# Moving the squaring of the MLP's hidden layer from ScalarE to VectorE, and one step later in VectorE's order

## The chip, the core and the metric

The kernel runs on one core of a Trainium2 chip. The metric is the device time in microseconds (us) of one execution, lower is better. Three executions of the kernel before took 1768.37 to 1771.72 us, with a median of 1769.95 us. TensorE (PE) multiplies matrices, VectorE (DVE), ScalarE (ACT) and GpSimd (POOL) work on tiles, and SyncE (SP) issues most of the DMAs. The engines run side by side, each in its own program order, and are held together by semaphores.

## The reference

Two layers (retention, chunked attention) and then a third block with several mixers, a cross attention and an MLP. The change touches the MLP alone, which is the last part of the program:

```
D_MODEL = 1024            # width of a token
D_FF = 4 * D_MODEL        # width of the hidden layer
SEQ = 512                 # tokens
...
h = rms_norm(x, norm_mlp)
y = square(relu(h @ mlp_w1))      # 512 x 4096
x = x + y @ mlp_w2                # 512 x 1024
```

All of it is in float32. Every matrix product is made of three products of rounded parts (high by high, low by high, high by low), so every operand has a "high" part (a copy rounded to fp32r) and a "low" part (the value minus its high).

## The kernel before

The MLP works in four quarters `q` of the hidden layer, 1024 hidden features each. One quarter has two halves on PE:

- **Eight input units** `j` = 0 to 7 (`in_block`, lines 2481 to 2483): 24 matmuls each, into the PSUM banks `acc[0]` and `acc[1]` by turns. A unit gives 128 hidden features of all 512 tokens. PE may start unit `j` when ACT has read unit `j-2` out of its bank (`y_relu`).
- **Seven products** `i` = 0 to 6 (`product_quarter`, `product_block`, lines 2509 to 2511): 24 matmuls each. The second matrix product is computed in the manner of Strassen and Winograd, with seven products of half size in place of eight. Their left operands are sums and differences of the squared units ("combos"), their right ones are sums and differences of blocks of `mlp_w2` (`block_sum`, line 725, half on POOL and half on DVE).

Between PE's unit and its use in a product, each unit goes through a chain over ACT and DVE:

1. ACT, `relu(q, j)`: relu of the PSUM bank into `ykeep` (units 0 to 3) or `ygroup[j % 2]` (units 4 to 7), line 1572, and then the square of it in place, line 1573.
2. DVE, `combos(q, j)`: one subtraction of 128x256 for units 0 to 3 (line 3384), three of them, each on the result of the one before, for units 4 to 7 (lines 3388 to 3390).
3. ACT, `combos_high(q, j)`: the high parts, 128x512 or 128x1280 elements, line 1579.
4. DVE, `combos_low(q, j)`: the low parts, same size, line 3395. Product 0 waits for those of units 0 to 3, product 1 for those of units 4 to 7. From unit 6 on, `relu(q, j)` waits for the low part of unit `j-2`, whose buffer it overwrites.

From unit 4 on the two engines also prepare the right operands: ACT `weights_high` (line 1585, right behind the relu step) and DVE `weights_low` (line 3401), 128x1024 elements each, and behind units 5 and 7 DVE does its half of a `block_sum`. POOL's half of the same sum waits for a `weights_low` of DVE. After unit 7 DVE goes on with the right operands of products 2 to 6 and with `add_product` (line 3417), which adds finished products into the output. Product 2 waits for the `add_product` of product 0 and for its own `weights_low`, product 3 for its own `weights_low`.

The order of each engine is the order in which the code is written; there is no planner. A helper `step` makes an instruction and lets the engine wait for its end.

Of the kernel before, what the change touches and what calls it, by code (L numbers as in the profile page):

```python
# [7 lines left out]
ALU = mybir.AluOpType  # L8
ACT = mybir.ActivationFunctionType
# [36 lines left out]
QUARTERS, IN_UNITS, PRODUCTS = 4, 8, 7  # L46
# [94 lines left out]
def build(nc, ins, out, known):  # L141

    ctx = ExitStack()
    with ctx:
# [3 lines left out]
        def sem(name):  # L148
            return ctx.enter_context(nc.semaphore(name))
# [41 lines left out]
        acc = [ctx.enter_context(nc.psum_tensor(f"acc{b}", [P, S], F32)) for b in range(2)]  # L191
# [21 lines left out]
        AC = Steps(sem("scalar_steps"), known.get("AC", {}))  # L213
        V = Steps(sem("vector_steps"), known.get("V", {}))
# [284 lines left out]
        def step(e, ins, steps, name=None):  # L499

            ins.then_inc(*steps.done(name))
            e.wait_ge(*steps.last())
# [7 lines left out]
        def roots(e, a, n, name):  # L510

            y, x, z = rs[:, 0, a:a + n], rs[:, 1, a:a + n], rs[:, 2, a:a + n]
            step(e, e.tensor_scalar(y.bitcast(I32), x.bitcast(I32), -0.5, RSQRT_MAGIC, ALU.mult, ALU.add), V)
            step(e, e.tensor_tensor(z, y, y, ALU.mult), V)
            step(e, e.scalar_tensor_tensor(out=z, in0=z, scalar=-RSQRT_K, in1=x, op0=ALU.mult, op1=ALU.mult), V)
            step(e, e.scalar_tensor_tensor(out=y, in0=z, scalar=RSQRT_K * RSQRT_C, in1=y, op0=ALU.add, op1=ALU.mult), V)
            step(e, e.tensor_tensor(z, y, y, ALU.mult), V)
            step(e, e.scalar_tensor_tensor(out=z, in0=z, scalar=1.0 / 0.375 ** 2, in1=x, op0=ALU.mult, op1=ALU.mult), V)
            step(e, e.scalar_tensor_tensor(out=z, in0=z, scalar=-10.0 / 3.0, in1=z, op0=ALU.add, op1=ALU.mult), V)
            step(e, e.scalar_tensor_tensor(out=y, in0=z, scalar=5.0, in1=y, op0=ALU.add, op1=ALU.mult), V, name)  # L520
# [181 lines left out]
        def y_pair(j):  # L702

            return ykeep[:, j, 0:3:2, :] if j < 4 else ygroup[j % 2][:, 0:2, :]
# [11 lines left out]
        def block_sum(e, steps, q, n, h):  # L716
            name, dst, a, b = SUMS[n]
            if n < 3:
                e.wait_ge(*V.at(f"w_lo{q}{n}{h}"))
            for x in (a, b):  # L720
                e.wait_ge(block_in[x], 16 * q + 16)
            e.wait_ge(*steps.last())
            for c in range(2):
                o, x, y = (block_half(m, h)[:, c * S:(c + 1) * S] for m in (dst, a, b))
                last = e.tensor_tensor(o, x, y, ALU.subtract)  # L725
            last.then_inc(*steps.done(f"{name}{q}{h}"))
# [250 lines left out]
        def _(e):  # L977
# [439 lines left out]
            for n in range(SLOTS + 2):  # L1417
# [20 lines left out]
                if 6 <= n < 10:  # L1438
                    j = n - 6
# [127 lines left out]
            def relu(q, j):  # L1567
                e.wait_ge(*PE.at(f"fi{q}{j}"))
                if q or j >= 6:
                    e.wait_ge(*V.at(f"y_lo{q if j >= 6 else q - 1}{j + 4 if j < 4 else j + 2 if j < 6 else j - 2}"))  # L1570
                o = y_pair(j)
                step(e, e.activation(o, acc[j % 2][:, :].rearrange("p (a n) -> p a n", a=2), ACT.Relu), AC, f"y_relu{q}{j}")
                e.activation(o, o, ACT.Square).then_inc(*AC.done(f"y_raw{q}{j}"))

            def combos_high(q, j):
                e.wait_ge(*V.at(f"y_sum{q}{j}"))
# [11 lines left out]
            for q in range(QUARTERS):  # L1588
                for j in range(IN_UNITS):
                    relu(q, j)  # L1590
                    if j >= 4:
                        weights_high(q, (j - 4) // 2, (j - 4) % 2)
                    if q == 0 and 1 <= j <= KT // 2:
                        token_out(2 * j - 2)
                        token_out(2 * j - 1)
                    combos_high(q, j)
                for i in range(PRODUCTS - 2):
                    for h in range(2):
                        weights_high(q, i + 2, h)
# [955 lines left out]
        def _(e):  # L2555
# [638 lines left out]
            for n in range(SLOTS + 2):  # L3194
# [29 lines left out]
                if 7 <= n < 11:  # L3224
                    j = n - 7
# [151 lines left out]
            for j in range(2, KT):  # L3377
                e.wait_ge(*AC.at(f"nfsq{j}"))
                step(e, e.tensor_tensor(dg[:, :], dg[:, :], fsq[:, j, :], ALU.add), V, "nfss" if j == KT - 1 else None)

            def combos(q, j):
                e.wait_ge(*AC.at(f"y_raw{q}{j}"))
                if j < 4:
                    e.tensor_tensor(ykeep[:, j, 1, :], ykeep[:, j, 0, :], ykeep[:, j, 2, :], ALU.subtract)\
                     .then_inc(*V.done(f"y_sum{q}{j}"))
                    return
                g = ygroup[j % 2]
                step(e, e.tensor_tensor(g[:, 2, :], ykeep[:, j - 4, 2, :], g[:, 1, :], ALU.add), V)
                step(e, e.tensor_tensor(g[:, 3, :], g[:, 2, :], ykeep[:, j - 4, 0, :], ALU.subtract), V)
                e.tensor_tensor(g[:, 4, :], g[:, 0, :], g[:, 3, :], ALU.subtract).then_inc(*V.done(f"y_sum{q}{j}"))  # L3390

            def combos_low(q, j):
                e.wait_ge(*AC.at(f"y_hi{q}{j}"))
                src, c, k = (ykeep[:, j, 0:2, :], slice(0, 2), j) if j < 4 else (ygroup[j % 2][:, :, :], slice(2, 7), j - 4)
                e.tensor_tensor(ycl[:, c, k, :], src, ych[:, c, k, :].bitcast(F32), ALU.subtract)\  # L3395
                 .then_inc(*V.done(f"y_lo{q}{j}"))

            def weights_low(q, i, h):
                s = product_slot(q, i, h)
                e.wait_ge(*AC.at(f"w_hi{q}{i}{h}"))  # L3400
                e.tensor_tensor(flat(wl[:, s, :, :]), block_half(PRODUCT[i][1], h), flat(wh[:, s, :, :]).bitcast(F32),  # L3401
                                ALU.subtract).then_inc(*V.done(f"w_lo{q}{i}{h}"))

            def add_product(q, i):
                last_of_all = q == QUARTERS - 1 and i == PRODUCTS - 1
                for n, (chain, r, c, sign) in enumerate(READS[i]):
                    for t in range(2):
                        e.wait_ge(*PE.at(f"last{t}" if last_of_all else f"fp{q}{i}1"))
                        if q == 0 and i == 0:
                            e.wait_ge(*AC.at(f"x_tokens{KT - 1}"))  # L3410
                        x, tt = token_tile(2 * r + t, c), 2 * r + t
                        f = rs[:, 0, tt:tt + 1] if sign > 0 else fneg[:, tt:tt + 1]
                        mark = f"x_add{q}{i}{n if len(READS[i]) > 1 else ''}{t}"
                        if n == len(READS[i]) - 1 and t == 1 and not last_of_all:
                            mark = f"x_read{q}{i}"
                        e.wait_ge(*V.last())
                        e.scalar_tensor_tensor(out=x, in0=CHAIN[chain][t][:, :].rearrange("p (k n) -> p k n", k=4),
                                               scalar=f, in1=x, op0=ALU.mult, op1=ALU.add).then_inc(*V.done(mark))

            for q in range(QUARTERS):  # L3420
                for j in range(IN_UNITS):
                    combos(q, j)
                    if j >= 4:
                        weights_low(q, (j - 4) // 2, (j - 4) % 2)
                    combos_low(q, j)
                    if j >= 5 and j % 2:
                        block_sum(e, V, q, (j - 5) // 2, 1)
                    if q == 0 and j == 2:
                        e.wait_ge(*PE.at("nfcols"))
                        step(e, e.tensor_scalar(rs[:, 1, 0:NT], st[:, 0:NT], 1.0 / D, EPS, ALU.mult, ALU.add), V)  # L3430
                        roots(e, 0, NT, None)
                        step(e, e.tensor_tensor(rs[:, 0, 0:NT], rs[:, 0, 0:NT], rs[:, 0, 0:NT], ALU.mult), V, "nfroot")
                        step(e, e.tensor_scalar(fneg[:, :], rs[:, 0, 0:NT], -1.0, None, ALU.mult), V)
                for i in range(PRODUCTS):
                    if i + 2 < PRODUCTS:
                        weights_low(q, i + 2, 0)
                    add_product(q, i)
                    if i + 2 < PRODUCTS:
                        weights_low(q, i + 2, 1)
                    if i < 2:  # L3440
                        block_sum(e, V, q, i + 2, 1)
# [102 lines left out]
```

## Time and profile before

| | before |
|---|---|
| median of three runs | 1769.95 us |
| the profiled execution | 1769.95 us |
| its span (first to last instruction) | 1768.1 us |
| PE busy | 1731.3 us, 98% of the span |
| DVE busy | 1082.8 us, 61% |
| POOL busy | 1022.8 us, 58% |
| ACT busy | 561.0 us, 32% |

The span is what the trace covers; 1.85 us of the measured time lie around it. The MLP takes the last 343 us or so. Times in the rows below are counted from the start of the span. Buffer numbers are left out of names: `mlp_kept` is `ykeep`, `mlp_group` is `ygroup`, `mlp_high` and `mlp_low` are the high and low parts of the combos, `mlp_blocks` are the blocks of `mlp_w2`, `wh` and `wl` are the high and low parts of the right operands, and `acc`, `ob`, `sc`, `st` and `bc` are PSUM banks.

### The profile page before, as it was taken

To read this page: it belongs to the slowest core of one execution; us is meant where nothing else is said; L and a number is where in the kernel's file an instruction comes from. 1 tells how busy PE (TensorE), PEld (TensorE's weight loads), DVE (VectorE), ACT (ScalarE), POOL (GpSimd) and SP (SyncE) were. 2 spreads that over 40 slices of the span, in tenths; PEclk is the share of its full clock that TensorE was granted. 3 is DMA by queue.
4 is the path that set the end of the run, shared out by engine and by line. 5 is a ranking of instruction groups with operands and counts; after the bars stand their busy time and mean duration, and the time that the engine had idled before them with its cause. 6 is when DMAs were issued, how large, how long until landed. Compare 5 with 4: busy or idle time off the path is not lost.

```text
span 1768.1 us, 25531 instructions
## 1 busy us (share of the span) xinstructions
PE 1731.3 (98%) x9082; PEld 1447.2 (82%) x9082; DVE 1082.8 (61%) x1690; ACT 561.0 (32%) x1050; POOL 1022.8 (58%) x780
## 2 busy tenths in 40 slices
PE   6999999999999999999999999998999999999998
PEld 3888888888888888888888877887788887878787
DVE  4755637376455455545553498798556479594958
ACT  3221221211222232222321126654433435243343
POOL 3657555689855445444656666977126483737362
PEclk9999999999999999999999999999999999999999
DMA  9523232285432232222322432211022152514211
GB/s 349 180 81 97 79 89 77 83 304 178 143 88 84 66 94 83 81 75 79 94 77 84 107 89 60 60 37 37 13 84 84 55 173 85 153 68 123 96 48 48
DMA packets 258925, 176.13 MB, mean 100 GB/s; under 512 B 5856, under 2 KB 241184, under 8 KB 257568
## 3 DMA queue, kind: packets, MB, share of 16 engines
q1 hardware_dynamic: 251776, 151.01, 28.6%
q10 hardware_dynamic: 7072, 24.07, 3.8%
q8 instruction: 51, 0.84, 0.2%
q14 instruction: 26, 0.21, 0.0%
HBM read 172.31 MB, written 2.62 MB: 99 GB/s over the span
## 4 chain that ended last, share of the span: by engine, by line
PE 87%; DVE 9%; ACT 2%; SPq 1%; issue 1%; DMA 0%; ACTq 0%; DVEq 0%
PE acc L425 13%; PE acc L427 13%; PE acc L426 13%; PE acc L2482 2%; PE acc L2483 2%; PE acc L2481 2%; PE sc L1815 2%; PE acc L473 2%; PE acc L474 2%; PE acc L475 2%; DVE mlp_blocks L725 1%; DVE mlp_low L3395 1%; PE acc L455 1%; PE acc L457 1%; PE acc L456 1%; PE sc L1720 1%
## 5 line engine op out<-in xcount | busy, mean ns | idle before, releaser
L873 POOL TENSOR_SCALAR wh<-raw 128x1024 fp32r<-128x1024 f32 (+1 forms) x168 | 194.0, 1155 | 491.8 <-PE acc L427 139.1
L876 POOL TENSOR_TENSOR wl<-raw,wh 128x512 fp32r<-128x512 f32 x328 | 456.1, 1411 | 14.0
L425 PE MATMUL acc<-hh,wh 128*128 128x512 f32 x672 | 275.3, 410 | 0.2 <-ACT att_q L1134 0.2
L427 PE MATMUL acc<-hh,wl 128*128 128x512 f32 x672 | 263.6, 392 | 0.0
L426 PE MATMUL acc<-hl,wh 128*128 128x512 f32 x672 | 263.1, 392 | 0.0
L425 PEld LDWEIGHTS acc<-hh,wh 128*128 128x128 f32 x672 | 126.9, 189 | 29.1 <-POOL wl L876 1.7
L427 PEld LDWEIGHTS acc<-hh,wl 128*128 128x128 f32 x672 | 127.0, 189 | 27.9
L426 PEld LDWEIGHTS acc<-hl,wh 128*128 128x128 f32 x672 | 127.3, 189 | 27.3 <-issue 2.4
L725 POOL TENSOR_TENSOR mlp_blocks<-mlp_blocks 128x512 f32<-128x512 f32 x32 | 55.3, 1749 | 81.0 <-DVE wl L3401 80.1
L2481 PE MATMUL acc<-hh,wh 128*128 128x512 f32 x256 | 99.9, 390 | 0.0
L2483 PE MATMUL acc<-hh,wl 128*128 128x512 f32 x256 | 99.6, 389 | 0.0
L2482 PE MATMUL acc<-hl,wh 128*128 128x512 f32 x256 | 99.6, 389 | 0.0
L425 PE MATMUL acc<-Yh,wh 128*128 128x512 f32 x240 | 94.9, 395 | 0.0
L427 PE MATMUL acc<-Yh,wl 128*128 128x512 f32 x240 | 93.5, 389 | 0.0
L426 PE MATMUL acc<-Yl,wh 128*128 128x512 f32 x240 | 93.4, 389 | 0.0
L966 POOL TENSOR_TENSOR wl<-raw,wh 128x512 fp32r<-128x512 f32 x64 | 91.3, 1447 | 2.7
L900 POOL TENSOR_TENSOR wl<-raw,wh 128x512 fp32r<-128x512 f32 x56 | 76.2, 1378 | 2.0
L1585 ACT ACTIVATE wh<-mlp_blocks 128x1024 fp32r<-128x1024 f32 x56 | 58.3, 1054 | 58.3 <-DVE mlp_blocks L725 21.8
L473 PE MATMUL acc<-wh,hh 128*128 128x256 f32 x256 | 74.3, 290 | 0.0
L475 PE MATMUL acc<-wh,hl 128*128 128x256 f32 x256 | 72.4, 283 | 0.0
L474 PE MATMUL acc<-wl,hh 128*128 128x256 f32 x256 | 72.4, 283 | 0.0
L3401 DVE TENSOR_TENSOR wl<-mlp_blocks,wh 128x1024 fp32r<-128x1024 f32 x56 | 71.4, 1286 | 0.0
(620 smaller groups left out, 4261.3 us busy)
## 6 DMA issues: line engine op xcount, KB each, us to landing
raw<-in_att_w_in SPq DMA_DIRECT2D x64, 512.0 KB, 3.9
raw<-in_ret_w_in SPq DMA_DIRECT2D x48, 512.0 KB, 3.8
raw<-in_mlp_w SPq DMA_DIRECT2D x32, 512.0 KB, 3.9
mlp_blocks<-in_mlp_w SPq DMA_DIRECT2D x16, 1024.0 KB, 4.9
ada_w<-in_ada_w ACTq DMA_DIRECT2D x8, 1536.0 KB, 7.1
raw<-in_w_in SPq DMA_DIRECT2D x23, 512.0 KB, 3.6
ada_w<-in_ada_w SPq DMA_DIRECT2D x16, 512.0 KB, 9.3
raw<-in_ret_w_out SPq DMA_DIRECT2D x16, 512.0 KB, 3.6
```

What stands on the lines that cost most here:

```text
L425: e.matmul(bank[:, :], wh[:, s, k, :], rhs_high(k), start=(start and k == 0), stop=False)
L426: e.matmul(bank[:, :], wh[:, s, k, :], rhs_low(k), start=False, stop=False)
L427: last = e.matmul(bank[:, :], wl[:, s, k, :], rhs_high(k), start=False, stop=(stop and k == k1 - 1))
L473: e.matmul(o, h, wh[:, s:s + 2, k, :], start=(k == 0), stop=False)
L474: e.matmul(o, h, wl[:, s:s + 2, k, :], start=False, stop=False)
L475: last = e.matmul(o, l, wh[:, s:s + 2, k, :], start=False, stop=(k == KT - 1))
L873: e.tensor_scalar(wh[:, s, 0:k1, :], raw[:, s, 0:k1, :], 1.0, 1.0, ALU.mult, ALU.mult).then_inc(high_done, 1)
L876: low = e.tensor_tensor(wl[:, s, k0:k0 + KT // 2, :], raw[:, s, k0:k0 + KT // 2, :], wh[:, s, k0:k0 + KT // 2, :].bitcast(F32), ALU.subtract)
L966: low = e.tensor_tensor(wl[:, s, k0:k0 + KT // 2, :], x[:, k0:k0 + KT // 2, :], wh[:, s, k0:k0 + KT // 2, :].bitcast(F32), ALU.subtract)
L2481: e.matmul(bank[:, :], wh[:, s, k, :], hh[:, k, :], start=(k == 0), stop=False)
L2482: e.matmul(bank[:, :], wh[:, s, k, :], hl[:, k, :], start=False, stop=False)
L2483: last = e.matmul(bank[:, :], wl[:, s, k, :], hh[:, k, :], start=False, stop=(k == KT - 1))
```

## The change

ACT's square (line 1573) goes, and with it ACT's wait between the relu and the square. A new function `squared` on DVE multiplies the relu's result by itself, in place. DVE's order within a unit is new: the square, `weights_low` of this unit, `combos_low` of the unit before, and then `combos` of this unit. The low part of unit 7 comes behind the loop over units.

```
             def relu(q, j):
                 e.wait_ge(*PE.at(f"fi{q}{j}"))
...
-                o = y_pair(j)
-                step(e, e.activation(o, acc[j % 2][:, :].rearrange("p (a n) -> p a n", a=2), ACT.Relu), AC, f"y_relu{q}{j}")
-                e.activation(o, o, ACT.Square).then_inc(*AC.done(f"y_raw{q}{j}"))
+                e.activation(y_pair(j), acc[j % 2][:, :].rearrange("p (a n) -> p a n", a=2), ACT.Relu)\
+                 .then_inc(*AC.done(f"y_relu{q}{j}"))
...
+            def squared(q, j):
+                o = y_pair(j)
+                e.wait_ge(*AC.at(f"y_relu{q}{j}"))
+                e.tensor_tensor(o, o, o, ALU.mult).then_inc(*V.done(f"y_raw{q}{j}"))
+
             def combos(q, j):
-                e.wait_ge(*AC.at(f"y_raw{q}{j}"))
+                e.wait_ge(*V.at(f"y_raw{q}{j}"))
...
             for q in range(QUARTERS):
                 for j in range(IN_UNITS):
-                    combos(q, j)
+                    squared(q, j)
                     if j >= 4:
                         weights_low(q, (j - 4) // 2, (j - 4) % 2)
-                    combos_low(q, j)
+                    if j:
+                        combos_low(q, j - 1)
+                    combos(q, j)
                     if j >= 5 and j % 2:
                         block_sum(e, V, q, (j - 5) // 2, 1)
...
+                combos_low(q, IN_UNITS - 1)
                 for i in range(PRODUCTS):
```

DVE's program before, units 5 and the start of 6 of a quarter (`mlp_group` is the buffer of units 5 and 7, `mlp_group_163` that of units 4 and 6; three combos, the low part of the right operand, the low part of the unit, DVE's half of a block sum):

```order
L3388 TENSOR_TENSOR mlp_group<-mlp_kept,mlp_group 128x256
L3389 TENSOR_TENSOR mlp_group<-mlp_group,mlp_kept 128x256
L3390 TENSOR_TENSOR mlp_group<-mlp_group 128x256
L3401 TENSOR_TENSOR wl<-mlp_blocks,wh 128x1024
L3395 TENSOR_TENSOR mlp_low<-mlp_group,mlp_high 128x5x256
L725 TENSOR_TENSOR mlp_blocks<-mlp_blocks 128x512 x2
L3388 TENSOR_TENSOR mlp_group_163<-mlp_kept,mlp_group_163 128x256
```

DVE's program in the changed kernel at the same place:

```order
L3383 TENSOR_TENSOR mlp_group<-mlp_group 128x512
L3405 TENSOR_TENSOR wl<-mlp_blocks,wh 128x1024
L3399 TENSOR_TENSOR mlp_low<-mlp_group_163,mlp_high 128x5x256
L3392 TENSOR_TENSOR mlp_group<-mlp_kept,mlp_group 128x256
L3393 TENSOR_TENSOR mlp_group<-mlp_group,mlp_kept 128x256
L3394 TENSOR_TENSOR mlp_group<-mlp_group 128x256
L725 TENSOR_TENSOR mlp_blocks<-mlp_blocks 128x512 x2
L3383 TENSOR_TENSOR mlp_group_163<-mlp_group_163 128x512
```

The three combos stood first in the unit and now stand last but for the block sum, behind the square, the right operand's low part and the low part of the other group buffer.

ACT's program before, unit 5 and the start of 6:

```order
L1572 ACTIVATE mlp_group<-acc 128x512
L1573 ACTIVATE mlp_group<-mlp_group 128x512
L1585 ACTIVATE wh<-mlp_blocks 128x1024
L1579 ACTIVATE mlp_high<-mlp_group 128x5x256
L1572 ACTIVATE mlp_group_163<-acc 128x512
```

ACT's program in the changed kernel at the same place:

```order
L1571 ACTIVATE mlp_group<-acc 128x512
L1584 ACTIVATE wh<-mlp_blocks 128x1024
L1578 ACTIVATE mlp_high<-mlp_group 128x5x256
L1571 ACTIVATE mlp_group_163<-acc 128x512
```

On ACT only the square is gone: the relu of unit 6 still stands behind the high part of unit 5. The orders of PE, POOL and SP are as before.

## Rows read from the trace of the kernel before

**Rows 1.** Windows: one period, from product 3 to the next quarter's product 3.

```profile
core 0: us, PE busy (x) PEld busy (x) DVE busy (x) ACT busy (x) POOL busy (x), PEclk, DMA share, GB/s
1575.24:1658.94 83.70, 82.25 (x360) 67.33 (x361) 59.34 (x63) 31.58 (x39) 44.37 (x32) 1.00 0.32 101
```

**Rows 2.** Waits of PE, 1450 to 1768 us (us in total, times, longest us).

```profile
PE st L2509 <- DVE wl L3401: 3.4, 4, 0.9
PE ob L2509 <- DVE xT L3417: 2.1, 4, 0.6
```

**Rows 3.** Waits of ACT, 1420 to 1768 us.

```profile
ACT mlp_high L1579 <- DVE mlp_group L3390: 18.9, 15, 2.1
```

**Rows 4.** DVE's timeline, units 5 to 7 of the second quarter (start, duration).

```profile
1551.08 1.49 DVE L3395 TENSOR_TENSOR mlp_low<-mlp_group,mlp_high 128x1280 fp32r<-128x1280 f32 x1 [0.21 <-ACT mlp_high L1579]
1552.71 1.29 DVE L725 TENSOR_TENSOR mlp_blocks<-mlp_blocks 128x512 f32<-128x512 f32 x2
1553.92 0.42 DVE L3388 TENSOR_TENSOR mlp_group<-mlp_kept,mlp_group 128x256 f32<-128x256 f32 x1
...
1554.83 0.43 DVE L3390 TENSOR_TENSOR mlp_group<-mlp_group 128x256 f32<-128x256 f32 x1
...
1556.60 2.51 DVE L3395 TENSOR_TENSOR mlp_low<-mlp_group,mlp_high 128x1280 fp32r<-128x1280 f32 x1 [0.20 <-ACT mlp_high L1579]
1559.03 1.52 DVE L3388 TENSOR_TENSOR mlp_group<-mlp_kept,mlp_group 128x256 f32<-128x256 f32 x1
...
1565.65 1.22 DVE L3401 TENSOR_TENSOR wl<-mlp_blocks,wh 128x1024 fp32r<-128x1024 f32 x1
```

**Rows 5.** POOL's timeline around the same units.

```profile
1556.47 3.79 POOL L725 TENSOR_TENSOR mlp_blocks<-mlp_blocks 128x512 f32<-128x512 f32 x2 [7.93 <-DVE wl L3401]
1566.95 2.54 POOL L725 TENSOR_TENSOR mlp_blocks<-mlp_blocks 128x512 f32<-128x512 f32 x2 [6.68 <-DVE wl L3401]
```

**Rows 6.** ACT's timeline, units 4 and 5 of the second quarter.

```profile
1540.89 0.60 ACT L1572 ACTIVATE mlp_group<-acc 128x512 f32<-128x512 f32 x1 [1.94 <-PE acc L2483]
1541.52 0.63 ACT L1573 ACTIVATE mlp_group<-mlp_group 128x512 f32<-128x512 f32 x1
1542.06 1.05 ACT L1585 ACTIVATE wh<-mlp_blocks 128x1024 fp32r<-128x1024 f32 x1
1543.57 1.27 ACT L1579 ACTIVATE mlp_high<-mlp_group 128x1280 fp32r<-128x1280 f32 x1 [0.46 <-DVE mlp_group L3390]
1546.33 0.60 ACT L1572 ACTIVATE mlp_group<-acc 128x512 f32<-128x512 f32 x1 [1.49 <-PE acc L2483]
```

**Rows 7.** Line 725: durations of all its instructions (ns, least, median, most).

```profile
L725 DVE TENSOR_TENSOR mlp_blocks<-mlp_blocks x32: 684/692/1777, 1469.0 to 1746.1; 128x512 f32<-128x512 f32 x32
```

**Rows 8.** PE's timeline: product 1's last matmul, the first ones of products 2 and 3.

```profile
1567.67 0.39 PE L2511 MATMUL sc<-wl,mlp_high 128*128 128x512 f32 x1
1568.63 0.50 PE L2509 MATMUL ob<-wh,mlp_high 128*128 128x512 f32 x1 [0.57 <-DVE xT L3417]
...
1575.24 0.47 PE L2509 MATMUL st<-wh,mlp_high 128*128 128x512 f32 x1 [0.87 <-DVE wl L3401]
```

**Rows 9.** First quarter: DVE's last step of the token scales, then unit 3; ACT's relu 4.

```profile
1456.00 0.17 DVE L3433 TENSOR_SCALAR mlp_minus<-rs 128x4 f32<-128x4 f32 x1
1456.20 0.42 DVE L3384 TENSOR_TENSOR mlp_kept<-mlp_kept 128x256 f32<-128x256 f32 x1
...
1457.20 0.58 ACT L1572 ACTIVATE mlp_group<-acc 128x512 f32<-128x512 f32 x1
```

**Rows 10.** PE's timeline behind the longest idle time that follows its first matmul.

```profile
28.99 0.77 PE L1647 MATMUL acc<-hh,wh 128*128 128x512 f32 x1 [2.99 <-DVE hl L2614]
...
30.41 0.63 PE L1647 MATMUL acc<-hh,wh 128*128 128x512 f32 x1
30.84 0.63 PE L1648 MATMUL acc<-hl,wh 128*128 128x512 f32 x1
```

**Rows 11.** Windows: the same stretch, columns as in rows 1.

```profile
28.00:30.00 2.00, 1.01 (x3) 0.84 (x4) 2.00 (x3) 0.80 (x2) 0.30 (x1) 0.50 1.10 366
```

## The prediction

> **What bounds the kernel now.** I read the windows over whole periods of a quarter first, then who waits for whom, then the timelines of DVE, ACT and POOL over one quarter. The windows show a quarter that takes 83.70 us with PE busy 82.25 us of it at a granted clock of 1.00, DVE busy 59.34 us and ACT 31.58 us [rows 1]. PE's units stand 5.44 us apart (ACT's relus 4 and 5 start at 1540.89 and 1546.33 [rows 6]), so 15 blocks of PE need 81.6 us, and some 2.1 us of a quarter are lost. The waits name the places: product 2 waits for the add of product 0 and product 3 for the low part of its right operand [rows 2]; on the timeline these are the steps 1567.67 to 1568.63 and then 1575.24 [rows 8]. Both are released by DVE. So PE is the bound nearly everywhere, but from unit 5 to product 3 DVE's own list already ends last: in that stretch DVE has idle gaps of only 0.2 us or so [rows 4], while its busy share of 71% over the quarter looks harmless. One number is enough to follow a quarter. The low part of product 2's right operand starts on DVE at 1565.65 [rows 4], 24.76 us after the start of relu 4 at 1540.89 [rows 6]. Everything behind it (two adds, the block sum, the next low parts) hangs on it back to back until product 3 starts. If that instruction starts X later against relu 4, products 2 and 3 start X later, and nothing gives it back, since PE has no other slack in the quarter. The time is then the sum of four X.
>
> **The change, part by part.** Removed: ACT's square, 0.63 us a unit [rows 6]. ACT is idle before every relu in those rows, and its high parts wait for DVE's third combo for 18.9 us in total [rows 3], so ACT's load bounds nothing. Added: a DVE multiplication of 128x512, all in SBUF, in each unit. The trace of before has no square on DVE; the nearest row is another two-operand instruction of 128x512, median 692 ns [rows 7]. Its bounds are 0.42 us (the 128x256 one, rows 4) and 1.78 us (the longest of rows 7). I take 0.69. The hand-over from relu to the first combo is no shorter by it: 0.69 us in place of 0.63.
>
> Moved: the combos, which stood first in the unit, now stand behind the right operand's low part and the low part of the previous unit. That is the main term. In before, DVE made the combos, and while ACT made their high part (1.27 us) DVE made the right operand's low part (1.22 us); the two lay side by side. Now, when DVE has finished the combos of unit j it has at most a block sum left before it waits for relu j+1, and ACT's relu j+1 stands in ACT's order behind the high part of unit j. Once DVE runs late, the two engines work by turns. One turn, from relu to relu, from rows 4, 6 and 7:
> - relu 0.60, and behind it, overlapped by 0.09, ACT's high part of the right operand, 1.05: it ends at 1.56. DVE's square (0.63 to 1.32) lies beside it.
> - DVE's low part of the right operand, 1.60 to 2.82.
> - the low part of unit j-1, 1.49, started 0.08 before the end: to 4.23.
> - three combos, 1553.92 to 1555.26, that is 1.34, less 0.08: to 5.5.
> - ACT's high part, 0.04 later, 1.27: to 6.8; the next relu starts at 6.75.
>
> So a turn is 6.75 us against PE's 5.44. DVE's half block sum (1.29) lies beside ACT's high part and costs nothing in unit 5. To this comes POOL. Its half block sum starts with the end of a DVE low part (after the first and the third of them) and slows the DVE instructions that follow: 2.51 in place of 1.49, and 1.52 in place of 0.42, together 2.1 us for one POOL pair [rows 4, 5]. In units 4 and 6 this falls on the turn. I take 2.1 us; the bounds are 0 and the pair's own undisturbed 2.54 us [rows 5].
>
> By the Trainium skill, page "SBUF — State Buffer", section "Who interferes with whom", a VectorE instruction with two SBUF inputs and a GpSimd instruction that reads SBUF shut each other out for a whole instruction. Rows 4 and 5 agree in kind. By that rule three short combos, each waiting for the one before, would let POOL in twice at full length, 2.54 us a pair, and the sum below would be 8 x 0.4 = 3.5 us larger.
>
> The walk, counted from relu 4:
> - unit 4: its previous unit is a small one, low part 0.69 in place of 1.49, so 5.95 + 2.1 = 8.05 to relu 5 (PE's own time would allow 5.44).
> - unit 5: 6.75, relu 6 at 14.8.
> - unit 6: 6.75 + 2.1, relu 7 at 23.65.
> - unit 7: combos end at 23.65 + 5.5 = 29.15, the block sum adds 1.2, the low part of unit 7 (now alone behind the loop, its high part hidden by the block sum) 1.4: product 2's low part starts at 31.75.
>
> X = 31.75 - 24.76 = 7.0 us. On PE it shows inside product 1 first: product 1 starts at 1562.45 (5.44 before 1567.9) and is through its first half at 1565.2, but the low part of unit 6 ends at 1540.89 + 23.65 + 4.23 = 1568.8, a stop of some 3.6 us, and that of unit 7 at about 1572.7, a second one of 2.5. These are parts of the 7.0, not more.
>
> Units 0 to 3 have turns of relu 0.60, square 0.69, low part 0.69, one combo 0.42, high part 0.63 with hand-overs of 0.04: 3.1 us. Even with 2 us of POOL on top that is inside 5.44, so they cost nothing in quarters 1 to 3. PE's banks hold too: unit 7 needs relu 5 at 1551.8, which ends at about 1549.6. In quarter 0 the token scales, a chain of small DVE steps, end at 1456.2, and unit 3's combo follows at once [rows 9]. Now the square of unit 3 and the low part of unit 2 stand between (0.69 + 0.69 less an overlap), relu 4 starts not at 1457.20 but about 1.5 later, and since ACT and DVE go by turns from there on, this is kept: 8.5.
>
> Sum: 8.5 + 3 x 7.0 = 29.5 us. The profiled execution has a span of 1768.1 and 1769.95 us with what lies around it, which is also the median of the runs. 1769.95 + 29.5 = 1799.5 us. With POOL's cost at its bounds, 0 and 2.54 for eight pairs, it would be 1782.7 and 1802.9; with the square at its bounds, which only counts where it outlasts the right operand's high part beside it (0.24 us of cover), at most 0.85 more per unit of 4 to 7, so 13 more, and nothing less.
>
> **The rivals.**
> - *PE's clock falls in the new stops (slower still).* Behind an idle time of 2.99 us PE ran 128x512 matmuls 0.43 us apart at a granted clock of 0.50, that is 1.2 GHz of 2.4 [rows 10, 11], against 5.44 / 24 = 0.23 in the MLP. The new stop inside product 1 is 3.6 us. By the Trainium skill, page "TensorE: Matmul & The Clock Gate", section "Part 1: The HAM clock gate", an array that has idled goes on at the half clock and has to be busy for a while before it is back. For it: rows 10 and 11. Against it: in those rows the work ahead of the idle time was thin (one-column matmuls), and here it is dense on both sides; and what runs slow in the second half of product 1 still waits for DVE. Price: up to 24 matmuls of product 2 at 0.20 us more, 4.8, less about 1.1 us that product 2 has before product 3 may start: up to 3.7 a quarter, say 2: 1808, at most 1814.
> - *Only DVE's added instructions count, ACT's part of the turn stays hidden.* It needs DVE to run ahead of ACT again after unit 4. For it: DVE has some 24 us idle in a quarter [rows 1]. Against it: that idle time lies in units 0 to 3, not here. Price: four squares at 0.61 after overlap, 2.4 a quarter: 1780.
> - *No difference.* The low parts could have slack that I misread. Against it: the margin is negative already [rows 2]. Time 1770.
> - *Faster.* DVE's list is the bound, and its waits for ACT's high part (0.2 us a unit, and about as much before unit 5's combos [rows 4]) go, because each low part now comes a unit later. If ACT's high part and relu lay wholly inside DVE's work, so that only these gaps counted and the square ran beside the wait that was there for ACT's, each quarter would gain about 0.85 us: 1766.5. It decides from the point at which DVE's list for a unit, without waits, is longer than ACT's turn; with 4.0 us of DVE between combos and next relu in before and at most 1.3 now, it isn't.
>
> **How the numbers follow.** Forecast 0.72, with a range of its own of 1791 to 1806 from the price of POOL; clock 0.12; added instructions alone 0.08; no difference 0.04; faster 0.04. The range 1789 to 1811 leaves out the last three and the upper edge of the second, under 0.2 together. A difference of 0.2% is 3.5 us, about what a measurement of this kernel can tell from none. Faster by more 0.03, within 0.05, slower by more 0.92.
>
> **What would show it.** In the profile after: periods of about 90.7 us between the first matmuls of product 3; PE waits in `product_block` for DVE's low parts of the group (`mlp_low`), in each product 1, of 3 to 4 and 2 to 3 us; ACT's relus 5, 6 and 7 standing 8.1, 6.8 and 8.9 us apart (4 to 5, 5 to 6, 6 to 7) in place of 5.44; ACT's relus no longer waiting for PE there, DVE's squares waiting for relus; the DVE square at 0.69 us; POOL's waits for `wl` longer. Wrong if relus 5 to 7 keep 5.44 us, or if PE still waits only at products 2 and 3 for under 1 us; the clock rival is right if the granted clock in a quarter's window is below 0.98.

## The result, and the profile after

| | before | after |
|---|---|---|
| median | 1769.16 us (4 runs) | 1799.32 us (4 runs) |
| the profiled execution | 1769.95 us | 1800.41 us |
| its span | 1768.1 us | 1798.6 us |
| DVE busy | 1082.8 us, 61% | 1116.3 us, 62% |
| ACT busy | 561.0 us, 32% | 538.4 us, 30% |
| PE busy | 1731.3 us, 98% | 1742.8 us, 97% |

The ratio of after to before is 1.0167 with a 95% interval of 1.0149 to 1.0184. The forecast was 1799.5 us in a range of 1789 to 1811.

The windows of the changed kernel, from product 3 of one quarter to product 3 of the next, answer to [rows 1] (the columns are those of rows 1):

```profile
1501.54:1591.90 90.36, 84.08 (x360) 67.93 (x360) 68.36 (x70) 25.84 (x31) 45.81 (x32) 0.98 0.30 93
```

A quarter takes 90.4 us where it took 83.7. PE's busy time rose by under 2 us: the rest is waiting. ACT's busy time fell by 5.7 us and DVE's rose by 9.0. Who PE waits for from 1450 us on answers to [rows 2]:

```profile
PE sc L2508 <- DVE mlp_low L3399: 19.2, 8, 4.3
PE ob L2508 <- DVE xT L3421: 2.4, 2, 1.2
PE st L2508 <- DVE wl L3405: 2.2, 4, 0.8
```

The first row is new: eight waits, two in each product 1, for the low parts of the group. The second and third are the old places. ACT's timeline of the second quarter, units 4 to 7, answers to [rows 6]:

```profile
1550.87 0.60 ACT L1571 ACTIVATE mlp_group<-acc 128x512 f32<-128x512 f32 x1
1551.36 1.05 ACT L1584 ACTIVATE wh<-mlp_blocks 128x1024 fp32r<-128x1024 f32 x1
1557.63 1.27 ACT L1578 ACTIVATE mlp_high<-mlp_group 128x1280 fp32r<-128x1280 f32 x1 [5.22 <-DVE mlp_group L3394]
1558.81 0.58 ACT L1571 ACTIVATE mlp_group<-acc 128x512 f32<-128x512 f32 x1
...
1565.47 0.58 ACT L1571 ACTIVATE mlp_group<-acc 128x512 f32<-128x512 f32 x1
...
1574.19 0.58 ACT L1571 ACTIVATE mlp_group<-acc 128x512 f32<-128x512 f32 x1
```

No relu waits for PE any more. Each stands right behind the high part of the unit before, and that one waits 5.22 us for DVE's third combo. The relus are 7.94, 6.66 and 8.72 us apart. DVE's timeline of the same units answers to [rows 4], POOL's to [rows 5]:

```profile
1552.45 1.23 DVE L3405 TENSOR_TENSOR wl<-mlp_blocks,wh 128x1024 fp32r<-128x1024 f32 x1 [0.26 <-ACT wh L1584]
1553.59 0.68 DVE L3399 TENSOR_TENSOR mlp_low<-mlp_kept,mlp_high 128x512 fp32r<-128x512 f32 x1
1554.19 1.52 DVE L3392 TENSOR_TENSOR mlp_group<-mlp_kept,mlp_group 128x256 f32<-128x256 f32 x1
1555.74 1.40 DVE L3393 TENSOR_TENSOR mlp_group<-mlp_group,mlp_kept 128x256 f32<-128x256 f32 x1
1557.18 0.42 DVE L3394 TENSOR_TENSOR mlp_group<-mlp_group 128x256 f32<-128x256 f32 x1
1559.42 0.69 DVE L3383 TENSOR_TENSOR mlp_group<-mlp_group 128x512 f32<-128x512 f32 x1 [1.82 <-ACT mlp_group L1571]
...
1582.37 1.22 DVE L3405 TENSOR_TENSOR wl<-mlp_blocks,wh 128x1024 fp32r<-128x1024 f32 x1
```

```profile
1553.75 3.11 POOL L725 TENSOR_TENSOR mlp_blocks<-mlp_blocks 128x512 f32<-128x512 f32 x2 [3.77 <-DVE wl L3405]
```

DVE idles 1.82 us before the square of unit 5: the time of ACT's high part and relu. So one engine idles while the other works, in both directions. The low part of product 2's right operand starts at 1582.37, that is 31.50 us after relu 4, against 24.76 before.

Executions already differ ahead of the MLP, where the kernels are the same. The first relu of the MLP on ACT, in the kernel before and then in the changed one:

```profile
1435.35 0.60 ACT L1572 ACTIVATE mlp_kept<-acc 128x512 f32<-128x512 f32 x1 [7.55 <-PE acc L2483]
```

```profile
1436.62 0.60 ACT L1571 ACTIVATE mlp_kept<-acc 128x512 f32<-128x512 f32 x1 [7.54 <-PE acc L2482]
```

So I compare the MLP by the span less the start of relu 0, in one profiled execution of each kernel: 332.75 us before, 361.98 after, a difference of 29.2. The table has it for all kernels, each from one profile and good to 0.1 us, as the spans are printed. Relu 0 itself stood anywhere from 1432.5 to 1439.2 us in their profiles, though nothing ahead of it differs. Each ratio is to the kernel before run beside it on the same chip, with medians of 1771.09 us for e1 to e4, 1770.43 for e5 to e8 and 1770.03 for e9 and e10. One execution each of e5 (9905.54 us) and e10 (6153.10 us) stood far above all others, and the ratios are taken without them, the medians with them. e4 and e8 leave out part of the block sums.

| kernel | median, us | ratio to before, 95% interval | MLP against before, us |
|---|---|---|---|
| after | 1799.32 | 1.0167 (1.0149 to 1.0184) | +29.2 |
| e1 square alone | 1781.31 | 1.0053 (1.0036 to 1.0070) | +11.6 |
| e2 order alone | 1807.41 | 1.0209 (1.0192 to 1.0227) | +37.7 |
| e3 relu ahead | 1777.94 | 1.0035 (1.0024 to 1.0047) | +7.9 |
| e4 short POOL sums | 1784.01 | 1.0072 (1.0055 to 1.0089) | +14.4 |
| e5 after again | 1799.36 | 1.0165 (1.0152 to 1.0178) | +29.4 |
| e6 PE kept busy | 1800.56 | 1.0168 (1.0155 to 1.0181) | +29.4 |
| e7 scales later | 1796.44 | 1.0149 (1.0134 to 1.0163) | +28.0 |
| e8 before, short POOL sums | 1763.21 | 0.9961 (0.9948 to 0.9973) | -6.1 |
| e9 before, sums on DVE | 1764.90 | 0.9967 (0.9954 to 0.9980) | -4.7 |
| e10 relu ahead, sums on DVE | 1774.40 | 1.0023 (1.0015 to 1.0032) | +4.1 |

### The profile page after: what moved, and what is told of

It reads as the page before. It is cut to its first block, busy times and chain, and to the rows that moved or that the text cites. A ratio compares the mean times of both kernels' runs of the same rounds, so it can differ in the third digit from the quotient of the medians.

```text
span 1798.6 us, 25531 instructions
## 1 busy us (share of the span) xinstructions
PE 1742.8 (97%) x9082; PEld 1452.8 (81%) x9082; DVE 1116.3 (62%) x1722; ACT 538.4 (30%) x1018; POOL 1025.0 (57%) x780
## 4 chain that ended last, share of the span: by engine, by line
PE 81%; DVE 14%; ACT 2%; issue 2%; SPq 1%; DMA 1%; ACTq 0%; DVEq 0%
PE acc L425 12%; PE acc L427 12%; PE acc L426 12%; DVE wl L3405 2%; PE sc L1814 2%; PE acc L473 2%; PE acc L474 2%; PE acc L475 2%; DVE mlp_low L3399 2%; PE acc L2481 2%; PE acc L2482 2%; PE acc L2480 2%; SPq L749 1%; PE acc L455 1%; PE acc L456 1%
## 5 line engine op out<-in xcount | busy, mean ns | idle before, releaser
L1584 ACT ACTIVATE wh<-mlp_blocks 128x1024 fp32r<-128x1024 f32 x56 | 57.8, 1053 | 53.3 <-PE sc L2510 13.7
```

## The experiments

The theory: DVE and ACT work by turns, because DVE makes the combos last in a unit and ACT's next relu stands behind the high part of those combos. Rivals: the added load on DVE is the cost wherever it stands, or PE's half clock behind its stops is a good part of it.

**The two halves of the change alone.** e1 has the square on DVE and DVE's old order:

```
                     squared(q, j)
+                    combos(q, j)
                     if j >= 4:
                         weights_low(q, (j - 4) // 2, (j - 4) % 2)
-                    if j:
-                        combos_low(q, j - 1)
-                    combos(q, j)
+                    combos_low(q, j)
...
-                combos_low(q, IN_UNITS - 1)
```

> The square is on VectorE, but VectorE's order within a unit is the old one (square, combos, right operand's low part, low part of this unit). Theory 'turns' (VectorE and ScalarE work by turns because the combos stand last in the unit and the next relu behind the high part): ScalarE's high part lies beside VectorE's right-operand low part again, so only VectorE's four added squares of a quarter count, some 2.2 us a quarter, together 7 to 10 us: 1777 to 1780 us. Rival 'load' (the added VectorE instruction and what it meets on the shared port is the cost, wherever it stands): 1799, as the changed kernel.

Measured: 1781.31 us, ratio 1.0053. That is 1.3 us above the upper end; its MLP part is 11.6 us over before, by one profile, and its median 10.2. 'load' with its 1799 falls. PE's waits are back at the old places, only longer:

```profile
PE ob L2508 <- DVE xT L3421: 10.6, 4, 2.7
PE st L2508 <- DVE wl L3405: 1.7, 2, 0.8
PE sc L2508 <- DVE wl L3405: 0.6, 1, 0.6
```

e2 has the square on ACT, as before, and DVE's new order:

```
                 for j in range(IN_UNITS):
-                    combos(q, j)
                     if j >= 4:
                         weights_low(q, (j - 4) // 2, (j - 4) % 2)
-                    combos_low(q, j)
+                    if j:
+                        combos_low(q, j - 1)
+                    combos(q, j)
...
+                combos_low(q, IN_UNITS - 1)
```

> The square stays on ScalarE, VectorE has the new order alone. Theory 'turns': a turn is relu 0.60 + square 0.63, ScalarE's high part of the right operand to 2.2, VectorE's low part to 3.45, low part of the unit before to 4.85, combos to 6.1, high part to 7.4: 0.65 us longer than in the changed kernel, so each quarter about 2.7 us worse than it: 1808 to 1812 us. Rival 'load': VectorE has nothing added, so 1770, at most 1775.

Measured: 1807.41 us, ratio 1.0209: the order alone costs more than the whole change. ACT's relus 4 to 7 of the second quarter:

```profile
1547.59 0.60 ACT L1572 ACTIVATE mlp_group<-acc 128x512 f32<-128x512 f32 x1 [1.95 <-PE acc L2483]
...
1556.20 0.58 ACT L1572 ACTIVATE mlp_group<-acc 128x512 f32<-128x512 f32 x1
...
1563.52 0.58 ACT L1572 ACTIVATE mlp_group<-acc 128x512 f32<-128x512 f32 x1
...
1572.90 0.58 ACT L1572 ACTIVATE mlp_group<-acc 128x512 f32<-128x512 f32 x1
```

They are 8.61, 7.32 and 9.38 us apart, each 0.66 more than in the changed kernel. That is ACT's square, which now stands in the turn ahead of the right operand's high part. In the changed kernel DVE's square lies beside that high part. So the two halves don't add: with the old order the square on DVE costs 10 to 12 us, with the new order it saves 8.

**The turn broken up.** e3 changes one thing in the changed kernel: ACT's order. Nothing is removed.

```
                 for j in range(IN_UNITS):
-                    relu(q, j)
-                    if j >= 4:
-                        weights_high(q, (j - 4) // 2, (j - 4) % 2)
+                    if j < 5:
+                        relu(q, j)
+                    if j == 4:
+                        weights_high(q, 0, 0)
...
+                    if 4 <= j < IN_UNITS - 1:
+                        relu(q, j + 1)
+                        weights_high(q, (j - 3) // 2, (j - 3) % 2)
                     combos_high(q, j)
```

> The changed kernel, with one thing changed on ScalarE: from unit 4 on, relu of unit j+1 and the high part of its right operand stand ahead of the high part of unit j. Nothing is removed from any engine. Theory 'turns': VectorE's square and right-operand low part no longer wait for ScalarE's high part of the unit before, so 20 to 23 us of the 30 come back: 1776 to 1779 us. Rival 'load': 1799. Rival 'clock' (part of the loss is PE's half clock behind its stops): cannot be told apart here, the stops go too.

Measured: 1777.94 us, ratio 1.0035. Of the 29.2 us in the MLP 21.3 came back. This is the experiment that settles the mechanism, since DVE's list is as in the changed kernel, and in units 4 to 7 so are the durations of its instructions. ACT's timeline, and then the start of unit 5 on DVE:

```profile
1550.96 0.60 ACT L1571 ACTIVATE mlp_group<-acc 128x512 f32<-128x512 f32 x1 [3.89 <-PE acc L2486]
1551.45 1.05 ACT L1584 ACTIVATE wh<-mlp_blocks 128x1024 fp32r<-128x1024 f32 x1
1552.40 1.27 ACT L1578 ACTIVATE mlp_high<-mlp_group 128x1280 fp32r<-128x1280 f32 x1
1556.40 0.60 ACT L1571 ACTIVATE mlp_group<-acc 128x512 f32<-128x512 f32 x1 [2.73 <-PE acc L2486]
```

```profile
1551.83 0.42 DVE L3398 TENSOR_TENSOR mlp_group<-mlp_group 128x256 f32<-128x256 f32 x1
1552.17 0.69 DVE L3387 TENSOR_TENSOR mlp_group<-mlp_group 128x512 f32<-128x512 f32 x1
```

The relus wait for PE again and stand 5.44 us apart in the last three quarters, and DVE has no gap left before the squares of units 5 to 7.

**POOL's part.** e4 is the changed kernel, e8 the kernel before, both with this edit:

```
             for c in range(2):
-                o, x, y = (block_half(m, h)[:, c * S:(c + 1) * S] for m in (dst, a, b))
+                n1 = 16 if h == 0 and n < 2 else S
+                o, x, y = (block_half(m, h)[:, c * S:c * S + n1] for m in (dst, a, b))
```

> The changed kernel with GpSimd's halves of the first two block sums (those that run beside units 4 to 7) cut from 512 to 16 columns an instruction; this part of the sums is left out. Theory 'turns': what remains is the turn without contention, 2.46 us less for each of two GpSimd pairs a quarter by the changed kernel's trace (1.10 + 0.98 on two combos and what the low part adds): 1779 to 1782 us. If contention falls elsewhere anyway or only the order counts: above 1790.

Measured: 1784.01 us, ratio 1.0072, 2 us above the upper end. The MLP part fell by 14.8 us, where 20 had been put. My expectation took 2.46 us a pair; the rows of the changed kernel above had shown 1.52 and 1.40 in place of 0.42 and 0.42, that is 2.08, and nothing on the low part. Four quarters with two pairs of 2.08 are 16.6. On the relus this came out: those of units 5 and 7 stand 5.90 and 6.68 us behind the ones before, 2.04 less each than in the changed kernel, 16.3 in all. Most of what is still missing, 1.4 us, was lost on PE, in the first quarter. The windows of product 2 in the first and second quarter of e4 (the granted clock is the last value but two):

```profile
1489.84:1497.78 7.94, 7.94 (x24) 6.35 (x25) 7.60 (x6) 3.07 (x3) 4.46 (x3) 0.68 0.01 2
1577.35:1583.94 6.59, 5.74 (x25) 4.46 (x25) 6.35 (x5) 2.32 (x3) 4.58 (x3) 1.00 0.00 0
```

In the first of them PE has no idle time left: it ran at a granted clock of 0.68, and product 3 had to wait for PE and not for DVE. That contention stands on the turn is confirmed, its size is the smaller one.

> The kernel before with GpSimd's halves of the first two block sums cut from 512 to 16 columns an instruction; this part of the sums is left out. By the turns theory with contention of 2.1 us a pair, VectorE's list is short enough for PE to be the bound: the loss of 2.1 us a quarter goes, 1762 to 1765 us. If PE's two waits a quarter had another cause: 1769 or more.

Measured: 1763.21 us, ratio 0.9961. From 1450 us on PE waits for nobody in this profile. So before the change, too, it was the contention with POOL that pushed DVE's list past PE.

**PE's clock.** e5 is the changed kernel again, as the reference for e6 and e7.

> The changed kernel once more, beside the next two on the same chip, as their reference: 1797 to 1801 us, 1.6 to 1.8% over the kernel before.

It gave 1799.36 us, as the first time. e6 gives PE work in its stop:

```
                 for h in range(2):
+                    if i == 1 and h == 1:
+                        e.wait_ge(*product_free(q, 3))
+                        for n in range(14):
+                            e.matmul(st[:, :], hh[:, 0, 0:P], hh[:, 0, :], start=True, stop=True, skip_group_check=True)
                     e.wait_ge(*V.at(f"w_lo{q}{i}{h}"))
```

> The changed kernel with 14 further matmuls of 128x512 (3.2 us at the full clock, results not used) that PE makes in its stop in the middle of product 1, so that it doesn't idle there for 3 to 4 us. Theory 'covered' (the half clock behind the stop falls on matmuls that wait for VectorE anyway): the granted clock of a quarter returns to 0.99 or more, and the time moves by less than 2 us against the changed kernel. Rival 'clock': 4 to 14 us faster than the changed kernel.

Measured: 1800.56 us, ratio 1.0168 against 1.0165; the MLP part is equal within 0.1 us. The clock itself did fall in the changed kernel. PE's timeline there, second quarter, in the middle of product 1:

```profile
1574.92 0.39 PE L2510 MATMUL sc<-wl,mlp_high 128*128 128x512 f32 x1
1578.52 0.77 PE L2508 MATMUL sc<-wh,mlp_high 128*128 128x512 f32 x1 [3.21 <-DVE mlp_low L3399]
1579.09 0.63 PE L2509 MATMUL sc<-wh,mlp_low 128*128 128x512 f32 x1
1579.51 0.63 PE L2510 MATMUL sc<-wl,mlp_high 128*128 128x512 f32 x1
...
1582.51 0.50 PE L2508 MATMUL sc<-wh,mlp_high 128*128 128x512 f32 x1 [1.09 <-DVE mlp_low L3399]
```

Its windows, the changed kernel's and then e6's:

```profile
1578.00:1580.00 2.00, 1.48 (x4) 1.22 (x5) 1.80 (x5) 0.34 (x1) 0.00 (x0) 0.54 0.00 0
...
1570.00:1590.00 20.00, 14.52 (x56) 10.80 (x55) 17.31 (x18) 6.93 (x7) 8.39 (x6) 0.91 0.00 0
```

```profile
1570.00:1590.00 20.00, 16.05 (x68) 12.01 (x66) 17.34 (x18) 7.68 (x8) 7.06 (x5) 1.00 0.00 1
```

Behind a stop of 3.21 us six matmuls ran 0.43 us apart, and then PE still waited 1.09 us for the next low part. In e6 the granted clock of the same stretch is 1.00, and nothing is gained. e6 did not undo every fall: over the 20 us around product 1 it shows 0.91, 1.00, 0.91 and 1.00 in the four quarters, where the changed kernel shows 0.74, 0.91, 0.86 (over 25 us) and 0.91. So the expected 0.99 or more came only in the second and the fourth quarter. Half of the falls gone and the others shorter, with no gain: from product 3 of the first quarter to that of the second e6, with a granted clock of 1.00, took 90.44 us, and the changed kernel, with 0.98, 90.41. In the changed kernel the fallen clock was real and as good as free.

It is free only as long as DVE is later than the slow matmuls. In e4's first quarter it cost 1.4 us (above). In e1 product 2 took 7.20 and 7.04 us in the first two quarters, at a granted clock of 0.76 and 0.77, against 6.57 at 1.00 in the other two, about 1 us together. In e5 it reached product 3 once, for under 0.2 us.

**The first quarter's excess.** e7 is the changed kernel with the token scales moved:

```
-                    if q == 0 and j == 2:
+                    if q == 0 and j == 4:
                         e.wait_ge(*PE.at("nfcols"))
```

> The changed kernel with the chain of 11 small VectorE steps for the token scales (first quarter only) moved from behind the combos of unit 2 to behind those of unit 4, where VectorE waits 1.8 us for ScalarE. Theory: the first quarter's excess of 3.3 us (relu 4 comes 3.3 us later against PE than before) is the chain of scales that ran late; without it relu 4 comes at most 0.6 us late and some 0.4 us of the chain stays visible in unit 4: 2.3 to 3 us faster than the changed kernel. Rival: the lateness comes from the squares and low parts of units 0 to 3 and stays: less than 1 us.

Measured: 1796.44 us. The intervals of e7 and e5 overlap, so the run times don't tell them apart. In the trace relu 4 comes 22.6 us after relu 0, against 23.9 in the changed kernel and 21.9 before, and the MLP part is 1.2 to 1.4 us shorter. The excess was taken too large when I wrote the expectation: of the 3.3 us by which relu 4 stood later on the clock of the trace, 1.3 lay ahead of the MLP. Of the remaining 2.0, 1.3 go with the chain of scales. That lies between theory and rival, and rests on one profile each.

**Two versions that follow.** If POOL's contention is what pushes DVE past PE, the two sums beside units 4 to 7 are cheaper on DVE itself. e9 is the kernel before with that:

```
                 for j in range(IN_UNITS):
                     split_in(q, j)
-                for n in range(len(SUMS)):
+                for n in range(2, len(SUMS)):
                     block_sum(e, G, q, n, 0)
...
-                e.wait_ge(*((V if h else G).at(f"{SUM_OF[i]}{q}{h}") if i in SUM_OF else (block_in[of], 16 * q + 16)))
+                e.wait_ge(*((V if h or SUM_OF[i] in ("T1", "T2") else G).at(f"{SUM_OF[i]}{q}{h}") if i in SUM_OF else (block_in[of], 16 * q + 16)))
...
                     combos_low(q, j)
+                    if j in (4, 6):
+                        block_sum(e, V, q, (j - 4) // 2, 0)
```

> The kernel before, whole, with GpSimd's halves of the first two block sums given to VectorE, behind the low parts of units 4 and 6. VectorE gets 1.29 us more for each and loses the 2.1 us of contention that each pair costs it, 0.8 us less for each, 1.6 us a quarter, of the 2.1 us that PE loses there: 1763 to 1766 us, which would beat both kernels. If VectorE's own work counts alone (+1.29 us twice a quarter): 1780 us.

Measured: 1764.90 us, ratio 0.9967, interval 0.9954 to 0.9980: it beats both kernels, clear of noise, and leaves nothing out. A quarter's window and PE's waits from 1420 us on:

```profile
1572.50:1655.10 82.60, 82.24 (x360) 67.37 (x360) 57.82 (x67) 31.55 (x39) 37.04 (x28) 1.00 0.32 102
```

```profile
PE st L2509 <- DVE wl L3401: 1.6, 4, 0.5
```

DVE has more work there and is busy for less time, 57.8 us in place of 59.3 [rows 1], since its instructions no longer wait for POOL's. PE's one remaining wait is 0.4 us a quarter.

e10 puts e3 and the sums on DVE together (the same edits, with the added sum behind `combos`):

> The changed kernel with relu of unit j+1 ahead of the high part of unit j, and GpSimd's halves of the first two block sums on VectorE. VectorE's list is then 4 squares longer than in the kernel before with the same sums on VectorE (2.4 us a quarter, of which some falls into PE's remaining slack): 1771 to 1777 us, so still not faster than the kernel before.

Measured: 1774.40 us, ratio 1.0023, in the expected range. Even with the turn broken up and the contention of these two sums gone, the square on DVE keeps the kernel behind the one before, if only by 4 us.

## Why the prediction was right, and where it wasn't, step by step

- **The bound.** That DVE's list from unit 5 to product 3 already ended last held. e8 and e9 show it from the other side: shorten that list and PE's waits go.
- **The turn.** Put at 6.75 us, 8.05 and 8.85 with POOL's pair; measured 6.66, 7.94 and 8.72. Each piece has its row: square 0.69, ACT's high part right behind the third combo, DVE's wait of 1.82 us. e3 confirms the cause and not only the number.
- **X.** Put at 7.0 us; 31.50 - 24.76 = 6.74 in the second quarter. The periods are 90.4, 90.7 and 90.45 us, 6.7 to 7.0 over before.
- **POOL's pair.** Put at 2.1 us from the rows of before, measured 2.08. The full 2.54 that I had derived from the Trainium skill, page "SBUF — State Buffer", section "Who interferes with whom", did not come. The rule does not need it: the other engine is shut out only while an instruction holds the port, and each of the two combos, 1.10 and 0.98 us longer, may have arrived when a POOL instruction, 1.27 us by half of the pair's 2.54, was a little under way. That is a reading of the rows, and no run tests it.
- **PE's stops.** Put at 3.6 and 2.5 us; the trace has 3.21 and 1.09 us of idle time in the second quarter, and matmuls at half pace between them. In place and order this was right. The second is smaller because the slow matmuls fill it: in e6, with a granted clock of 1.00 there, it is 2.37 us.
- **Units 0 to 3: a size that was wrong and cost nothing.** I put their turn at 3.1 us with 2 us of POOL on top and called it free inside 5.44. In the second quarter of the changed kernel square, low part and combo took 1.08, 1.77 and 1.51 us in units 2 and 3, 4.36 in place of 1.80, so POOL's splits cost 2.6 us a unit. Relus 3 and 4 start right behind the high part of the unit before, with no wait for PE: the reserve that I had in mind was used up. It was still free, if only just: relu 4 stands 21.76 us behind relu 0, four times 5.44, in the last three quarters of both kernels.
- **The first quarter: a step that failed in part.** I let the chain of token scales start when it had started before, and put relu 4 at 1.5 us late. The chain started 16.8 us after relu 0 in place of 13.9, with squares of units 0 and 2 that took 1.42 and 1.27 us, and then ran 4.8 us in place of 6.9: five of its eleven steps had taken 0.98 to 1.22 us, and now only three took 0.83 to 1.21, the others under 0.2. Relu 4 came 2.0 us late, and the first quarter cost 8.7 in place of 8.5. That the sum came within 0.3 us of the 29.2 in the trace is luck: the three later quarters were put 0.5 us too large together and the first 0.2 too small.
- **The clock rival.** Its first half happened: behind a new stop of 3.2 to 4.3 us in each quarter PE ran at the lower level of 1.2 GHz (0.54 granted from 1578 to 1580 us). Its price was put at 2 us a quarter and was none by e6, because what ran slow was waiting for DVE. This was the ground that I had named against it. The sign that I had set for this rival, a granted clock below 0.98 in a quarter's window, came all the same: the periods show 0.98, 0.96 and 0.98. It was a sign of the clock and not of its price. By the Trainium skill, page "TensorE: Matmul & The Clock Gate", section "Part 1: The HAM clock gate", an idle array drops to half rate. The trace agrees: the matmuls behind the stop start 0.43 us apart, where they start 0.23 apart elsewhere in the MLP.
- **"Only DVE's added instructions count".** Its price of 1780 us is near what e1 measured, 1781.3, for the old order. It is the right account of half of the change and the wrong one of the whole.

## What to carry to other kernels

When two in-order engines hand work back and forth, ask for each unit what each has left to do while the other works; a reorder that puts the producing step last in one engine's unit, while the other has its next input behind the consuming step, makes both idle by turns, though over a quarter they are busy only 76% and 29% of the time. Before moving work from a third engine, look at what the moved instruction will stand beside: the same square cost 10 to 12 us in one order and saved 8 in another. A helper engine whose instructions lengthen those of the critical one can be slower help than none: e9 moved the two sums from POOL to DVE and gained 5 us.

## What the runs showed of the hardware that I had not expected

- PE's granted clock fell in the middle of dense work, after stops of 3.21 us (0.54 in the following 2 us), where the only case in the trace of before had thin work ahead of it. In e6, with stops of at most 2.4 us, the stretch stood at 1.00 in two quarters and at 0.91 in the other two. In e4, behind stops of 2.38 and 0.97 us, product 2 of the first quarter ran at 0.68.
- Giving DVE 1.29 us more work twice a quarter made it 1.5 us a quarter less busy (e9), since two-input instructions beside a POOL one had been up to 1.1 us longer than without it (1.52 in place of 0.42 us, [rows 4]). Busy time is not work.
- DVE's square, one tensor read as both inputs and written in place, took 691 to 694 ns in units 4 to 7, the same as two separate tensors (median 692, [rows 7]). Line 3383 of the changed kernel, durations in ns (least, median, most):

```profile
L3383 DVE TENSOR_TENSOR mlp_group<-mlp_group x16: 691/693/694, 1461.1 to 1756.0; 128x512 f32<-128x512 f32 x16
```
